# A gated attention layer on eight cores: another order of the steps inside the four slots of an attention head, with a third buffer of exponentials and a shorter table of distance factors

### Which function is being tuned?

```python
h = rmsnorm(x, norm_gain)
q_a, k_a, v_a, z_a, u_b, v_b, z_b, q_c, z_c, gates = split(h @ w_in)
# branch A: 12 query heads of 128, 4 key/value heads, |t - s| <= 128
scores = einsum(q, k) / sqrt(128) - slope[head] * |t - s|     # masked outside the window
probs = softmax(concat([scores, sink[head]]))[..., :-1]
o_a = (probs @ v) * silu(z_a)
# branch B: u * (w_spatial @ layernorm(gelu(v)) + b), in chunks of 128 rows, times silu(z_b)
# branch C: 4 heads of 256 attend to 256 memory rows; out times silu(z_c)
o_c = (softmax(q_c @ k_mem.T / sqrt(256)) @ v_mem) * silu(z_c)
merged = (o_a @ w_br_a) * sig(g_a) + (o_b @ w_br_b) * sig(g_b) + (o_c @ w_br_c) * sig(g_c)
y = rmsnorm(x + merged @ w_out, final_gain)
```

### What was edited?

In slots 1 to 14 the order inside a slot is new: the denominator stands behind the second pack of scores instead of behind the fourth, the two value steps stand behind the fourth and the sixth pack instead of at the slot's start, and their multiplications stand just ahead of the eighth pack. The cross-attention's values move behind their scores, denominator and sum. The exponentials have a third buffer, which lies where the last gate slabs of branch C lie, so these projections (z of chunks 24 to 31) move from behind slot 13 to behind slot 14. Slots 16 to 18 have 12 projection steps each, where they had 8, 12 and 12. The table of distance factors has 384 columns instead of 896, so ScalarE's exp for a head is shorter, and a pack with two key blocks is multiplied in two instructions. The ring between ScalarE and VectorE has 4 buffers instead of 3.

```diff
@@ -59,8 +59,7 @@
 def slot_main(tt, i):
 
     if i >= 16:
-        first, last = ((0, 8), (8, 20), (20, 32))[i - 16]
-        return [("vb", 0, n // 4, n % 4) for n in range(first, last)]
+        return [("vb", n // 32, n % 32 // 4, n % 4) for n in range(12 * (i - 16), 12 * (i - 15))]
     if i >= 12:
         return [("qc", i - 12, dc, s, p) for dc in range(2) for s in range(2) for p in range(4)]
     out = [("q", i, s, p) for s in range(2) for p in range(4)]
@@ -73,7 +72,7 @@
 
 def slot_side(i):
 
-    sc, den, pv = [], [], [[], []]
+    sc, den, pv = [], [], [[], [], [], []]
     if 1 <= i <= 12:
         sc = [("sc", i - 1, pi) for pi in range(8)]
     elif 13 <= i <= 16:
@@ -82,18 +81,18 @@
         den = [("den", i - 2)]
     elif 14 <= i <= 17:
         den = [("cden", i - 14)]
+    last = [("esum", i - 1)] if 1 <= i <= 12 else [("cesum", i - 13)] if 13 <= i <= 16 else []
     if 3 <= i <= 14:
-        pv = [[("rbz", i - 3), ("pv", i - 3, 0), ("pv", i - 3, 1)], [("pvm", i - 3, 0), ("pvm", i - 3, 1)]]
-    elif 15 <= i <= 18:
+        h = i - 3
+        pv = [[("rbz", h)], [("pv", h, 0)], [("pv", h, 1)], [("pvm", h, 0), ("pvm", h, 1)]]
+    elif i >= 15:
         c = i - 15
-        pv = [[("cpv", c, 0, 0), ("cpv", c, 0, 1)],
-              [("cpvm", c, 0, 0), ("cpvm", c, 0, 1), ("cpv", c, 1, 0), ("cpv", c, 1, 1), ("cpvm", c, 1, 0),
-               ("cpvm", c, 1, 1)]]
-    q = len(sc) // 2
-    last = [("esum", i - 1)] if 1 <= i <= 12 else [("cesum", i - 13)] if 13 <= i <= 16 else []
-    if i >= 15:
-        return pv[0] + pv[1] + sc[:q] + den + sc[q:] + last
-    return pv[0] + sc[:q] + den + sc[q:q + 1] + pv[1] + sc[q + 1:] + last
+        both = [("cpv", c, 0, 0), ("cpv", c, 0, 1), ("cpvm", c, 0, 0), ("cpvm", c, 0, 1),
+                ("cpv", c, 1, 0), ("cpv", c, 1, 1), ("cpvm", c, 1, 0), ("cpvm", c, 1, 1)]
+        return sc[:1] + den + sc[1:] + last + both
+    q = len(sc) // 4
+    return (sc[:q] + den + sc[q:2 * q] + pv[0] + pv[1] + sc[2 * q:3 * q] + pv[2] + sc[3 * q:4 * q - 1] + pv[3]
+            + sc[4 * q - 1:] + last)
 
 
 def steps(tt):
@@ -146,14 +145,12 @@
         yield ("sink",)
     for i in range(19):
         yield from weave(slot_main(tt, i), slot_side(i))
-        if i == 13:
+        if i == 14:
             for ch in range(24, 32):
                 for s in range(2):
                     yield ("z", ch, s)
-    for k in (1, 2):
-        for tb in range(8):
-            for p in range(4):
-                yield ("vb", k, tb, p)
+    for n in range(36, 96):
+        yield ("vb", n // 32, n % 32 // 4, n % 4)
     yield ("ln",)
     for g in range(12):
         yield from weave([("ub", g, s, p) for s in range(2) for p in range(4)],
...
...
@@ -334,14 +331,14 @@
         def smc(nm, i=0, n=1):
             return SM[:, SMC[nm] + i:SMC[nm] + i + n]
 
-        V_OFF, KT_OFF, Q_OFF, E_OFF, HTH_OFF = 0, 8192, 16384, (20480, 26624), 16384
-        UG_OFF, T1_OFF, SQ_OFF = (24576, 25600), (26624, 28672), 30720
+        V_OFF, KT_OFF, Q_OFF, E_OFF, HTH_OFF = 0, 8192, 16384, 20480, 16384
+        UG_OFF, T1_OFF = (24576, 25600), (26624, 28672)
         Vt = view("AR", V_OFF, 4096, BF16).rearrange("p (b c) -> p b c", c=512)
         kTt = view("AR", KT_OFF, 4096, BF16).rearrange("p (g t) -> p g t", t=1024)
         hTh = view("AR", HTH_OFF, 4096, BF16).rearrange("p (k t) -> p k t", t=256)
         hmem = view("HX", 0, 4096, BF16).rearrange("p (k t) -> p k t", t=256)
         gbuf = view("AR", 0, 12288, BF16).rearrange("p (b c) -> p b c", c=1536)
-        sqj = view("AR", SQ_OFF, 512, BF16)
+        sqj = view("HX", 0, 512, BF16)
         mT = view("AR", 0, 16384, BF16).rearrange("p (c t) -> p c t", t=1024)
         rstdB = view("HX", 4096, 1024, F32)
         dg = view("HX", 0, 1024, F32)
@@ -378,7 +375,13 @@
             return view("AR", Q_OFF + (h % 2) * 2048, 1024, BF16)
 
         def e_buf(h):
-            return view("AR", E_OFF[h % 2], 3072, BF16)
+            return view("OT", 59392, 3072, BF16) if h % 3 == 2 else view("AR", E_OFF + (h % 3) * 6144, 3072, BF16)
+
+        def ec_buf(c):
+
+            if c == 3:
+                return gbuf[:, 0:4, 1024:1536]
+            return view("AR", E_OFF + c * 4096, 2048, BF16).rearrange("p (b q) -> p b q", q=512)
 
         def qc_buf(c):
             return view("HX", 0, 2048, BF16) if c % 2 == 0 else view("AR", Q_OFF, 2048, BF16)
@@ -393,10 +396,10 @@
 
 
         def ef_of(n):
-            return view("OT", 49152 + (n % 3) * 1536, 384, F32)
+            return view("OT", 49152 + (n % 4) * 1536, 384, F32)
 
         def dec_of(h):
-            return view("OT", 53760 + (h % 2) * 3584, 896, F32)
+            return view("OT", 55296 + (h % 2) * 1536, 384, F32)
 
         def gate_of(s):
             return GN[:, s * 512:s * 512 + 512]
@@ -636,13 +639,12 @@
                         ins.then_inc(full[b], 1)
                     elif kind == "cpv":
                         c, s, dc = step[1:]
-                        Ec = e_buf(c)
                         b = take("pv", ("cpv", tt, c, s, dc))
                         pe.wait_ge(*DONE[("csc", tt, c, s, 1)])
                         for mb in range(2):
                             ins = pe.matmul(psb(b, 512),
                                             lhsT=Vc[:, mb, c * 256 + dc * 128:c * 256 + (dc + 1) * 128],
-                                            rhs=Ec[:, mb * 1024 + s * 512:mb * 1024 + (s + 1) * 512],
+                                            rhs=ec_buf(c)[:, 2 * mb + s, :],
                                             start=(mb == 0), stop=(mb == 1))
                         ins.then_inc(full[b], 1)
                     elif kind == "vb":
@@ -814,8 +816,8 @@
                                 act.wait_ge(decayed, npk - 8)
                             act.activation(out=dec_of(h), in_=ND[:], func=AF.Exp,
                                            scale=slopes[h]).then_inc(dec_set, 1)
-                        if npk >= 3:
-                            act.wait_ge(decayed, npk - 2)
+                        if npk >= 4:
+                            act.wait_ge(decayed, npk - 3)
                         act.wait_ge(*FULL[nm])
                         act.activation(out=ef_of(npk)[:, 0:n], in_=psb(BANK[nm], n), func=AF.Exp,
                                        scale=SCALE_A).then_inc(evict[BANK[nm]], 1)
@@ -840,9 +842,8 @@
                     elif kind == "csc":
                         c, s, mb = step[1:]
                         nm = ("csc", tt, c, s, mb)
-                        o = mb * 1024 + s * 512
                         act.wait_ge(*FULL[nm])
-                        act.activation(out=e_buf(c)[:, o:o + 512], in_=psb(BANK[nm], 512), func=AF.Exp,
+                        act.activation(out=ec_buf(c)[:, 2 * mb + s, :], in_=psb(BANK[nm], 512), func=AF.Exp,
                                        scale=SCALE_C).then_inc(evict[BANK[nm]], 1)
                     elif kind == "vb" and step[3] == 3:
                         k, tb = step[1:3]
@@ -1031,14 +1032,18 @@
                     elif kind == "sc":
                         h, pi = step[1:]
                         js, Et = PACKS[tt][pi], e_buf(h)
-                        n, e0 = sum(NJ[j] for j in js), EO[js[0]]
-                        nd0 = (5 if len(js) == 1 else 4) * 128 if pi == 0 else 0 if pi == 7 else 256
+                        e0 = EO[js[0]]
                         if pi == 0:
                             dve.wait_ge(dec_set, 12 * tt + h + 1)
                         dve.wait_ge(*DONE[("sc", tt, h, pi)])
-                        dve.scalar_tensor_tensor(out=Et[:, e0:e0 + n], in0=ef_of(npk)[:, 0:n], scalar=3.0e38,
-                                                 in1=dec_of(h)[:, nd0:nd0 + n], op0=ALU.min,
-                                                 op1=ALU.mult).then_inc(decayed, 1)
+                        o = 0
+                        for j in js:
+                            nd0, n = {0: 256, 1: 128}.get(j, 0), NJ[j]
+                            ins = dve.scalar_tensor_tensor(out=Et[:, e0 + o:e0 + o + n],
+                                                           in0=ef_of(npk)[:, o:o + n], scalar=3.0e38,
+                                                           in1=dec_of(h)[:, nd0:nd0 + n], op0=ALU.min, op1=ALU.mult)
+                            o += n
+                        ins.then_inc(decayed, 1)
                         npk += 1
                     elif kind == "esum":
                         h = step[1]
@@ -1077,12 +1082,12 @@
                                           op=ALU.mult).then_inc(evict[BANK[nm]], 1)
                     elif kind == "cesum":
                         c = step[1]
-                        Ec = e_buf(c)
+                        Ec = ec_buf(c)
                         dve.wait_ge(*FULL[("cden", tt, c - 1) if c else ("den", tt, 11)])
                         dve.wait_ge(*DONE[("csc", tt, c, 1, 1)])
                         dve.wait_ge(*DONE[("csc", tt, c, 1, 0)])
```

(10 more changed lines are left out.)

### What does the profiler show before the change?

The page is one execution under the profiler, slowest core; times in us unless marked ns, Lnnn a source line. Parts: engine busy times, 40 slices in busy tenths (PEclk is TensorE's granted clock), DMA queues, the critical chain, the costliest instruction groups (busy, mean ns, idle before and its releaser), DMA issues.

```text
span 2733.8 us, 34710 instructions; the slowest of 8 cores (2725.3 to 2733.8 us)
## 1 busy us (share of the span) xinstructions
PE 2669.3 (98%) x12845; PEld 1245.7 (46%) x12845; DVE 820.7 (30%) x1405; ACT 624.9 (23%) x1189; POOL 257.0 (9%) x413
## 2 busy tenths in 40 slices
PE   7999999999999999999999999999999999999997
PEld 3444554444444444444444445444444444444443
DVE  6330563132622122222450008604153112222224
ACT  3221443243111111010121125424311111011112
POOL 1000221100000000000000002210000000000000
PEclk8999999999999999999999999999999999999998
DMA  9745876435455554444996444443544444444474
GB/s 220 150 76 88 138 129 126 78 70 88 75 106 107 106 108 77 77 76 79 260 236 119 77 75 96 101 75 69 96 70 71 77 77 75 80 78 77 78 194 145
DMA packets 81875, 287.00 MB, mean 105 GB/s; under 512 B 9136, under 2 KB 9520, under 8 KB 80432
## 3 DMA queue, kind: packets, MB, share of 16 engines
q0 software_dynamic: 55440, 201.74, 44.8%
q1 hardware_dynamic: 26272, 83.05, 10.0%
HBM read 469.57 MB, written 16.91 MB: 178 GB/s over the span
## 4 chain that ended last, share of the span: by engine, by line
PE 92%; DMA 3%; DVE 2%; issue 1%; ACT 1%; POOL 0%; DVEq 0%; SPq 0%; ACTq 0%; POOLq 0%
PE ps L457 88%; DMA GN<-row 2%; PE ps L613 1%; PE ps L595 1%; DMA row<-IV 1%; DMA OT<-xs 1%; PE ps L633 0%; PE ps L643 0%; PE ps L603 0%; POOL GN L1253 0%; DVE OT L1223 0%; PE ps L666 0%; DVE IV L1069 0%; DVE hT L926 0%; ACT HX L898 0%
## 5 line engine op out<-in xcount | busy, mean ns | idle before, releaser
L457 PE MATMUL ps<-hT,RG 128*128 128x512 bf16 (+1 forms) x7296 | 1630.5, 379 | 3.5 <-ACT AR L852 1.9
L457 PEld LDWEIGHTS ps<-hT,RG 128*128 128x128 bf16 x7296 | 710.8, 98 | 828.3 <-issue 7.1
L457 PE MATMUL ps<-OT,RG 128*128 128x512 bf16 x2048 | 458.3, 379 | 0.0
L1235 POOL DMA_DIRECT2D RG<-wall x384 | 205.0, 537 | 2253.9 <-PE ps L457 2189.3
L1168 DVE TENSOR_TENSOR GN<-ps,GN 128x512 f32<-128x512 f32 x192 | 132.7, 691 | 833.7 <-PE ps L457 830.5
L881 ACT ACTIVATE GN<-ps 128x512 f32<-128x512 f32 x192 | 114.0, 596 | 896.2 <-PE ps L457 896.1
L457 PEld LDWEIGHTS ps<-OT,RG 128*128 128x128 bf16 x2048 | 200.2, 98 | 240.7
L457 PE MATMUL ps<-RG,AR 128*128 128x512 bf16 x1056 | 228.4, 379 | 0.7 <-DVE AR L1175 0.7
L457 PE MATMUL ps<-RG,hT 128*128 128x512 bf16 x1008 | 225.3, 381 | 0.0
L1039 DVE SCALAR_TENSOR_TENSOR AR<-OT 128x384 bf16<-128x384 f32 (+1 forms) x192 | 113.4, 618 | 271.2 <-ACT OT L820 270.2
L457 PEld LDWEIGHTS ps<-RG,AR 128*128 128x128 bf16 x1056 | 103.2, 98 | 125.6 <-issue 1.7
(11 more groups left out here) (145 smaller groups left out, 1115.8 us busy)
## 6 DMA issues: line engine op xcount, KB each, us to landing
RG<-wall POOLq DMA_DIRECT2D x384, 512.0 KB, 6.1
GN<-row SPq DMA_DIRECT2D x32, 512.0 KB, 5.1
OT<-xr SPq DMA_DIRECT2D x16, 1024.0 KB, 16.5
y<-OT SPq DMA_DIRECT2D x32, 512.0 KB, 3.4
OT<-xs SPq DMA_DIRECT2D x8, 1024.0 KB, 10.9
HX<-xr SPq DMA_DIRECT2D x16, 512.0 KB, 6.3
OT<-xt SPq DMA_DIRECT2D x16, 512.0 KB, 21.2
OT<-xh SPq DMA_DIRECT2D x4, 512.0 KB, 7.5
```

The source lines that it names most:

```text
L457: ins = pe.matmul(psb(b, n), lhsT=lhsT, rhs=rhs, start=(i == 0), stop=(i == total - 1))
L1235: pool.dma_start(out=RG[:, n % NSLOT, :], in_=wall[row * 128:(row + 1) * 128, :]).then_inc(landed[n % NSLOT], 16)
```

### How fast was the old version?

| quantity | value |
|---|---|
| time, median of 3 (range) | 2735.28 us (2731.86 to 2739.7) |
| the profiled execution: time, span of its slowest core (core 6) | 2735.3 us, 2733.8 us |
| spans of the 8 cores | 2725.3 to 2733.8 us |
| mean granted TensorE clock of the cores | 0.991 to 0.994 |
| busy on core 6: PE, DVE, ACT, POOL | 2669.3, 820.7, 624.9, 257.0 us |
| stretch 1650 to 1745 us (nine heads of the second half): PE, DVE, ACT busy | 90.66, 83.85, 50.87 of 95.00 us |
| exp of a pack (L820, ACT), mean | 482 ns |
| distance factors on a pack (L1039, DVE), mean | 618 ns |
| reciprocal (L1069, DVE), mean | 1749 ns |
| GpSimd's multiplication rbz (L1253), mean | 2158 ns |

### What was predicted before the run?

The prediction took TensorE to bound the kernel: 2735.3 us, less 19 us of old waits, plus 15 us of new waits for the denominator, gave about 2731 us, with a range of 2713 to 2746 us.

### Faster or slower?

Slower: a run takes 1.3% more time than it did.

The changed kernel is slower: the ratio of its time to the time before is 1.0128, with a 95% interval of 1.0111 to 1.0145, that is 2771.1 us against 2735.3 us. (Its undisturbed executions took 2770.68 and 2771.42 us; the others, up to 3280.66 us, ran with a whole die at a lower clock and are left out.)

What follows compares the result with a forecast made beforehand.

Steps and rivals of the forecast that it cites:

- TensorE as the bound: Whole kernel: TensorE busy 2669.3 of 2733.8 us on core 6; no matmul added or removed, so only its attention waits move.
- the waits that go: Attention slots and cross-attention: TensorE's waits of values for a bank and scores for ScalarE; some 19 of 22.1 us go.
- The wait from the order alone: Denominator in slots with few projections, some eleven: about 3 us of VectorE's chain against 2.1 us cover, near 0.9 us each.
- The standstill beside GpSimd: VectorE stands still while GpSimd multiplies; in some heads this falls into the sum, adding up to 1.9 us.
- The other side: Standstill meets the sum in nearly every head: denominator waits 2 us in 20 of 24, near 2756 us; slower, chance 0.24.

### Why the change made the kernel slower, and where the prediction failed

The main cause is the distance between a head's last pack of scores and its denominator in TensorE's order. Within it VectorE has to finish the factors and the sum of the exponentials. The change shortened it twice, by moving the denominator ahead and by moving the values away from the slot's start. TensorE's waits for the sum grew from 0.7 to 50.5 us by it. Of these, 34.2 us need a second thing, VectorE standing still while GpSimd multiplies: they went when that multiplication was cut. In the second half of the rows, where a slot has eight groups of projections, a group takes 0.86 us, a pack 0.16 us and the two value steps 1.3 us together, as the spacing in the timelines shows. That gives, in most heads (an estimate; waits on the slowest core; GpSimd's multiplication stands at the slot's start in the first three rows and behind the fourth pack in the others):

| kernel | TensorE's work between last pack and denominator | waits for the sum | time against before |
|---|---|---|---|
| before | 5 groups, 4 packs, values: 6.2 us | 0.7 us | 1 |
| before, with the denominator alone moved behind the second pack | 4 groups, 2 packs, values: 5.1 us | 6.2 us | 0.9956 (0.9927 to 0.9984) |
| changed, values put back | 4 groups, 2 packs, values: 5.1 us | 4.5 us | 0.9928 (0.9902 to 0.9955) |
| changed, denominator put back | 3 groups, 4 packs: 3.2 us | 22.7 us | 0.998 (0.9941 to 1.0019) |
| changed, the values' multiplications moved behind the sum, which shifts the last pack one group ahead | 3 groups, 2 packs: 2.9 us | 27.5 us | 1.0025 (1.0014 to 1.0037) |
| as changed | 2 groups, 2 packs: 2.0 us | 50.5 us | 1.0128 (1.0111 to 1.0145) |

Neither move alone makes the kernel measurably slower; together they cost 50.5 us of waits. With the values alone put back the kernel took 2715.21 us; their matmuls and GpSimd's multiplication went back together, and no run shows what either would do by itself.

**TensorE as the bound, and the waits that go: right.** The prediction said that only TensorE's waits can move, and that some 19 of 22.1 us of old waits would go: the values for a bank, the cross-attention's for the same, the scores for ScalarE. None of the three is left in the trace of the changed kernel, so all 22.1 us went.

**The wait from the order alone: named, but too small.** The prediction had about 0.9 us a wait, some 10 us in all: exp, factors and sum take 3 us against 2.1 us of work on TensorE, in eleven slots. With GpSimd's multiplication cut to 8 columns, which leaves just this wait, it was 16.3 us: 13.8 us in ten waits of the second half, nine of them near 1.46 us, and 2.5 us in six of the first half. In that kernel the sum was done 3.6 us after the last pack (from 1707.54 to 1711.13 us), not 3. Part of what was missed is ScalarE: in the changed kernel it moves a block of queries out of PSUM for 0.60 us (from 1703.58), between the last pack at 1703.43 and that pack's exp at 1704.08.

**The standstill beside GpSimd: the step that failed.** The prediction saw that VectorE stands still while GpSimd multiplies, but let this fall into the sum in some heads only and put all new waits at 15 us, which left some 5 us for it. The new waits were 50.5 us, and 34.2 of them went when GpSimd's multiplication was cut to 8 columns. In the changed kernel it meets the factors or the sum in all eleven heads between 1640 and 1810 us, and all eight cores have 45.6 us or more of the waits. In GpSimd's order the multiplication stands behind a weight load that the end of a slot's projections releases, and the border of two slots is where VectorE adds up: in seven of the eleven heads it followed that load directly, in four it waited 0.7 to 2.0 us more for the spread reciprocal. No run moved this load, or the multiplication by itself, so that the load fixes the meeting is argued and not shown. The program's order alone does not fix it: with the values' multiplications behind the sum, cores 1 to 5 had the meeting in nearly every head and 24.3 to 27.5 us of waits, while core 6 ran the same program in the same execution with 7.1 us and ended some 30 us earlier; what puts a core in one pattern or the other stays open. In the timeline of the changed kernel the multiplication starts at 1706.32, and the sum's last instruction, 128 columns, takes 2.14 us beside it and 0.22 us without. The Trainium skill says in "SBUF — State Buffer", section "Who interferes with whom", that VectorE and GpSimd share a pair of ports as an exclusive lock, that an operation of VectorE with two inputs in SBUF contends with one of GpSimd that reads SBUF, and that the later one blocks until the first is done. By that rule a late sum ends only when the multiplication does, and the trace agrees: the multiplication took 2.54 us and ended at 1708.86, the sum's last instruction, begun 0.48 us behind it, at 1708.94.

**The clock: left out of the sum.** With nine of these waits between 1640 and 1780 us, 31.0 us of them in all, the granted clock of that stretch fell to 0.90, where it had been 1.00. After the wait of 3.38 us that ended at 1736.10, four projection matmuls took 1.91 us instead of 1.03 us, for some 5 us. With ten spare matmuls ahead of the wait in ten heads, the clock in this stretch was 1.00, and the kernel took 7.4 us less than without them, though it did more. The Trainium skill describes such a case in "TensorE: Matmul & The Clock Gate", section "HAM oscillation — how this bites in real kernels": a wait in each pass of a loop brings the half clock back in each pass, and the time lost at half clock comes on top of the waits. The trace agrees in part: after the wait of 3.39 us that ended at 1709.09, the next four matmuls took 1.03 us.

**The other side was named, and still too small.** The prediction's strongest way to a slower kernel was this very one, 2 us in 20 of 24 heads and 2756 us. It was 20 heads, but 2.5 us each, and the clock came on top. With 0.24 for slower, the prediction took as the exception what was the rule on every core of the changed kernel.

**The sum, closed.** From the kernel before to the changed one are 35.8 us (2771.05 against 2735.28). The waits account for 27.7 of them: 50.5 us are new, 22.1 and 0.7 are gone. Some 8 us remain, while the mean granted clock of the slowest core fell from 0.992 to 0.988. From the kernel with the values put back to the changed one are 55.9 us (2771.1 against 2715.2), 46.0 of them waits for the sum (50.5 against 4.5), and about 10 us remain. The clock can account for that: with the spare matmuls the waits fell by 18.8 us and some 21.5 us of work came in (an estimate, from 0.86 us for four), yet the time fell by 7.4 us, which puts what the clock gave back near 10 us. How this divides between the two halves of the rows stays open.

### What carries over to other kernels?

When a step is moved in an in-order program, recount what now lies between each producer and its consumer, also for the pairs whose steps stayed in place: here the values' matmuls had been the cover of another wait. When steps are spread by their number, moving one step shifts the others too, so count the new order and do not assume it: moving the values' multiplications, which are no work of TensorE, put the last pack one group of projections earlier. Where two engines block each other, find out what starts each. If the starts can hang on the same event, as the border of a slot, price the collision in every head as a case of its own; here it was that case in the changed kernel, and in another order some cores had it and some did not. A wait on TensorE that recurs in each pass should be priced with the clock that it costs.

### What did the runs show of the hardware that was not expected?

- Spare matmuls paid: 100 more of 512 columns, placed ahead of waits, took 7.4 us off the time.
- The length of one wait does not decide whether the clock falls. With the values put back at the slot's start, a wait of 2.09 us was followed by matmuls at the lower level (1.91 us for four), while after a wait of 3.39 us that ended at 1709.09 us in the changed kernel the next four took 1.03 us, at full clock.
- A small operation of VectorE is hit as hard as a large one: the sum's last instruction took 0.22 us by itself and 2.14 us beside GpSimd's multiplication.
- The cores of one execution can settle in different patterns of one program. With the values' multiplications behind the sum, core 6 had 7.1 us of waits for the sum and a span of 2710.6 us, and core 5 had 27.5 us and 2744.4 us, at granted clocks of 0.993 and 0.988.
